# Weight rows of a streamed decoder step: one run of memory per partition, or two

**Profile.** How to read it: one execution, slowest core, us unless ns; L and a number is a source line. 1 busy time by engine, 2 the same in 40 slices (tenths; PEclk the granted TensorE clock), 3 DMA queues, 4 the chain that set the end, 5 groups by cost and what they waited for, 6 DMA issues and landing times.

```text
span 587.3 us, 6618 instructions; the slowest of 8 cores (585.5 to 587.3 us)
## 1 busy us (share of the span) xinstructions
PE 464.0 (79%) x2012; PEld 333.9 (57%) x2012; DVE 484.4 (82%) x462; ACT 398.9 (68%) x317; POOL 11.4 (2%) x28
## 2 busy tenths in 40 slices
PE   4699989888875977978767678877877788776884
PEld 4577857675434655656545456554655454444583
DVE  2766797999799999897888879888888877777796
ACT  4765785768696778566665766766767667576673
POOL 2020000100000000000000000000000000000000
PEclk9989987989995989779898997989989989889898
DMA  8999999999999999999999999999999999999991
GB/s 245 333 338 333 345 339 335 342 336 347 346 329 337 348 343 345 346 344 326 341 344 348 340 333 350 343 343 345 350 342 341 341 344 339 345 341 345 344 289 36
DMA packets 21077, 193.84 MB, mean 330 GB/s; under 512 B 2696, under 2 KB 2969, under 8 KB 4660
## 3 DMA queue, kind: packets, MB, share of 16 engines
q1 hardware_dynamic: 20740, 193.24, 96.5%
q0 software_dynamic: 304, 0.21, 0.1%
HBM read 192.85 MB, written 0.58 MB: 329 GB/s over the span
## 4 chain that ended last, share of the span: by engine, by line
DMA 45%; PE 19%; DVE 17%; issue 9%; ACT 8%; SPq 1%; DVEq 0%; ACTq 0%
DMA raw<-w_down 18%; DMA raw<-w_up 18%; DVE w_lo L884 13%; PE acc L377 7%; PE acc L378 7%; ACT w_hi L639 6%; DMA raw<-w_out 6%; DMA raw<-w_in 3%; PE acc L412 1%; PE acc L414 1%; PE acc L413 1%; DVE gate_y L1138 1%; PE tp L469 0%; DVE gate_y L1136 0%; PE tp L468 0%
## 5 line engine op out<-in xcount | busy, mean ns | idle before, releaser
L884 DVE TENSOR_TENSOR w_lo<-raw,w_hi 128x2048 fp32r<-128x2048 f32 x178 | 401.1, 2288 | 81.6 <-ACT w_hi L639 57.0
L639 ACT ACTIVATE w_hi<-raw 128x2048 fp32r<-128x2048 f32 x178 | 333.8, 1907 | 126.1 <-DMA raw<-w_up 54.0
L377 PE MATMUL acc<-w_hi,mix 128*112 128x512 f32 x416 | 181.3, 436 | 57.9 <-DVE w_lo L884 55.7
L378 PE MATMUL acc<-w_lo,mix 128*112 128x512 f32 x416 | 174.8, 420 | 0.0
L377 PEld LDWEIGHTS acc<-w_hi,mix 128*112 128x112 f32 x416 | 79.2, 190 | 105.3 <-issue 83.1
L378 PEld LDWEIGHTS acc<-w_lo,mix 128*112 128x112 f32 x416 | 79.7, 191 | 21.8
L377 PE MATMUL acc<-w_hi,h_st 128*112 128x512 f32 (+1 forms) x176 | 68.8, 401 | 27.8 <-DVE w_lo L884 26.1
L377 PE MATMUL acc<-w_hi,a 128*122 128x512 f32 (+1 forms) x144 | 60.6, 423 | 11.9 <-DVE w_lo L884 11.6
L378 PE MATMUL acc<-w_lo,h_st 128*112 128x512 f32 (+1 forms) x176 | 66.2, 386 | 0.0
L377 PEld LDWEIGHTS acc<-w_hi,h_st 128*112 128x112 f32 x176 | 32.7, 186 | 49.0 <-issue 42.2
L378 PE MATMUL acc<-w_lo,a 128*122 128x512 f32 (+1 forms) x144 | 58.7, 410 | 0.0
(11 more groups left out here) (146 smaller groups left out, 284.3 us busy)
## 6 DMA issues: line engine op xcount, KB each, us to landing
raw<-w_up SPq DMA_DIRECT2D x32, 2048.0 KB, 17.5
raw<-w_down SPq DMA_DIRECT2D x19, 2048.0 KB, 17.7
raw<-w_in SPq DMA_DIRECT2D x34, 1024.0 KB, 15.4
raw<-w_up SPq DMA_DIRECT2D x24, 1024.0 KB, 15.8
raw<-w_out SPq DMA_DIRECT2D x16, 1024.0 KB, 15.8
raw<-w_down SPq DMA_DIRECT2D x3, 1024.0 KB, 17.0
raw<-w_down SPq DMA_DIRECT2D x4, 512.0 KB, 16.7
raw<-w_down SPq DMA_DIRECT2D x4, 256.0 KB, 15.4
```

The costliest lines, as they stand in the source:

```text
L377: pe.matmul(bank, lhs, hi, start=first, stop=False)
L378: return pe.matmul(bank, lhs, lo, start=False, stop=last)
L639: act.activation(w_hi[:, p % HI, :], raw[:, p % RAW, :], ACT.Copy).then_inc(hi_done, 1)
L884: dve.tensor_tensor(w_lo[:, p % LO, :], raw[:, p % RAW, :], w_hi[:, p % HI, :].bitcast(F32), ALU.subtract).then_inc(lo_done, 1)
```

**Starting point.**

| | before |
|---|---|
| time, median of 3 (lowest to highest) | 589.87 us (588.86 to 589.97) |
| span of the profiled execution's slowest core | 587.3 us (all cores 585.5 to 587.3) |
| busy share of PE, DVE, ACT | 79%, 82%, 68% |
| mean granted TensorE clock, die 0 and die 1 | 0.931, 0.927 |
| read from HBM by one core | 192.85 MB |
| packets of SyncE's queue | 20740 |

**Reference program.**

```python
def block(x, ...):
    h = rmsnorm(x, g_mix_pre)
    p = h @ w_in                                  # 2048 x 4352
    ya, new_pool = pool_mixer(p[..., :o1], pool_prev, start, pool_w, pool_scale)
    yb, new_conv = short_conv_mixer(p[..., o1:o2], p[..., o2:o3], p[..., o3:o4], conv_prev, conv_w)
    yc, v_rows = sgu_mixer(p[..., o4:o5], p[..., o5:], sgu_norm, sgu_w, sgu_b)
    mix = jnp.concatenate([ya, yb, yc], axis=-1) @ w_out          # 2048 x 2048
    x = x + rmsnorm(mix, g_mix_post)
    f, new_ffn = conv_ffn(rmsnorm(x, g_ffn_pre), ffn_prev, ffn_up, ffn_conv_w, ffn_conv_b, ffn_down)
    x = x + rmsnorm(f, g_ffn_post)                # ffn_up 2048 x 11264, ffn_down 5632 x 2048
    return x, new_pool, new_conv, new_ffn, v_rows
```

**Patch.**

`SUBROWS = 2` cuts the row of each partition in two equal runs for all pieces up to 175: two of 4 KB for a single piece, two of 8 KB for a pair. Each transfer keeps its bytes, its place in the order, its wait and its buffer. In memory there are now 8 planes of 32 runs instead of 4 planes of 32 runs twice as long; the two runs of a partition lie one plane apart. Pieces 176 and on keep their layout. The host's `apart` lays the weights out to match.

```diff
--- before.py
+++ after.py
@@ -83,7 +83,7 @@
 HC = C // 2
 NB = ND + 1
 RAW, HI, LO = 8, 4, 3
-GROUP, PAIR_GROUP = 4, 4
+GROUP, PAIR_GROUP, SUBROWS = 4, 4, 2
 PAIRED, UNPAIRED = 74, (PIECES - 5) // 2 * 2
 
 
@@ -104,6 +104,10 @@
 K_ALL = K_SUM + NR
 
 
+def subrows(p):
+    return SUBROWS if p < UNPAIRED else 1
+
+
 def build():
     nc = bass.Bass("TRN2", target_bir_lowering=False)
 
@@ -144,11 +148,12 @@
 
     def interleaved(p):
 
-        return weights(p).rearrange("(h j g c) -> h g j c", h=2, j=GROUP, c=PIECE)[p % 2]
+        subs = subrows(p)
+        return weights(p).rearrange("(h j g c) -> h g j c", h=2, j=subs * GROUP, c=PIECE // subs)[p % 2]
 
     def interleaved_pair(p):
 
-        return weights(p).rearrange("(j g c) -> g j c", j=PAIR_GROUP, c=2 * PIECE)
+        return weights(p).rearrange("(j g c) -> g j c", j=SUBROWS * PAIR_GROUP, c=2 * PIECE // SUBROWS)
 
     def paired(p):
         return PAIRED <= p < UNPAIRED
@@ -1356,10 +1361,12 @@
         out = np.empty((len(w) // 2, 2 * P * PIECE), np.float32)
         for i in range(len(out)):
             if PAIRED <= first + 2 * i < UNPAIRED:
-                rows = w[2 * i:2 * i + 2].transpose(1, 0, 2).reshape(P // PAIR_GROUP, PAIR_GROUP, 2 * PIECE)
+                rows = w[2 * i:2 * i + 2].transpose(1, 0, 2).reshape(P // PAIR_GROUP, SUBROWS * PAIR_GROUP,
+                                                                     2 * PIECE // SUBROWS)
                 out[i] = rows.transpose(1, 0, 2).reshape(-1)
             else:
-                rows = w[2 * i:2 * i + 2].reshape(2, P // GROUP, GROUP, PIECE)
+                subs = subrows(first + 2 * i)
+                rows = w[2 * i:2 * i + 2].reshape(2, P // GROUP, subs * GROUP, PIECE // subs)
                 out[i] = rows.transpose(0, 2, 1, 3).reshape(-1)
         return out
```

**Forecast.** The prediction took memory traffic to bound the kernel, with the DMA engines busy all the time from 40 us on. It summed 589.9 + 1 (packets) - 2.7 (evener finish) = 588.2 us, 8 times in 10 between 583.5 and 594 us.

**Effect.** The kernel now needs 2.5% more time.

The kernel became slower: 603.84 us (603.17 to 607.12) against 589.51 us (588.86 to 589.97), ratio 1.0249 with a 95% interval of 1.0228 to 1.0271, or about 14.3 us.

A forecast was written before the change was run, and what follows sets the result against it.

The forecast's parts named there:

- The stream sets the time, and 1% of its rate is worth 5.4 us: From 40 us on: DMA engines always busy, only stream rate counts; 184.5 MB take about 539 us at 342.5 GB/s.
- A packet costs about 1 ns beyond its bytes, so 1,000 more are 1 us at the most: Split singles and pairs: 16,000 added packets, 1,000 for each engine, add 1 us at most if memory sets the rate.
- Shorter runs finish more evenly and give half a per cent of the rate: Split pieces: 4 KB runs let engines change planes twice as often and finish more evenly, an estimated gain of 2.7 us.
- The rival that was given for a slower kernel: Single pieces, 77.6 MB, lose 3% as short runs cost engines more: 597 us; slower by over 0.2% had chance 0.28.

**Why the prediction was wrong.**

**The main cause.** The kernel became 14.3 us slower (ratio 1.0249, interval 1.0228 to 1.0271) because its single pieces, 0 to 73, now come in 4 KB packets from the new layout, 8 planes of 32 runs. With these pieces alone split it took 599.65 us against 589.05, 10.6 us more. Two parts make up most of it:

- The start. With only pieces 0 to 17 split the kernel took 594.41 us against 589.6, 4.8 us more. Between 15 and 45 us the engines move 282 to 299 GB/s instead of 335 to 338. Here the layout counts too: in 4 planes of 64 runs instead of 8 planes of 32, 4 KB packets moved 317 to 324 GB/s, and with all single pieces laid out so the whole kernel took 595.81 us against 589.05, 6.8 us more instead of 10.6.
- The steady rate. From 45 to 160 us 4 KB packets move 328 to 331 GB/s instead of 340 (core 6), in each of three layouts, that of before among them. Two 4 KB packets keep an engine 395 ns where one of 8 KB kept it 381. The 56 single pieces from 18 on bring 56 x 128 / 16 = 448 more packets for each engine, and 448 x 14 ns = 6.3 us. With the 4.8 us of the start this makes 11.1 us, against 10.6 measured.

A third loss is in neither account. From 200 to 240 us, at the end of the single pieces, the DMA engines of the slowest core were only 93% busy and moved 299 GB/s; at the 333 GB/s that it had moved in the 40 us before, the same bytes would have taken 4 us less. On the average of the eight cores (322 against 331 GB/s) it is about 1 us. With the single pieces alone split the cores moved 304 to 335 GB/s there, with the 4 planes 334 to 337. What let the engines run out of transfers is not shown.

**The stream sets the time, and 1% of its rate is worth 5.4 us: right in the main.** The DMA engines were 98 to 100% busy at the start, 99 to 100% from 45 to 200 us and in the stage of the pairs, and the time followed the rate; the exception is the stretch from 200 to 240 us, with 93 to 100%. With only the first 18 pieces split, the 4.9 us that were lost by the 18th MB (66.0 us against 61.1) were still missing at the 182nd (569.0 us against 564.2). The Trainium skill, "DMA: Bandwidth & Descriptors", section "Where 436 GB/s comes from", puts the ceiling of the engines' way into SBUF at 435 GB/s and the share of memory for each of two streaming cores at about 358. The trace agrees with the first: 8 KB more cost an undisturbed packet 302 ns, which is 27.1 GB/s for one engine and 434 for 16. The stream itself, with all cores at work, ran at 340 to 343 GB/s, 4 to 5% below the second.

**A packet costs about 1 ns beyond its bytes, so 1,000 more are 1 us at the most: this step failed.** It was worked out from the stages with 8 KB and 16 KB packets, at 342 and 343 GB/s, and carried over to 4 KB. Its own sum was off too: 383 against 382 ns for 8 KB is what half a packet more costs, so these rows give about 2 ns for a packet and 2 us for 1,000. That slip is small; carrying the cost over to 4 KB is what failed. An undisturbed packet really has 7 to 9 ns of its own (159, 309 and 611 ns for 4, 8 and 16 KB). From 16 to 8 KB this was nearly hidden, as each packet waits some 70 ns for every 8 KB anyway, and these waits shrank with the packet: 382 ns against 380, or 3 ns for each added packet. From 8 to 4 KB it is not hidden: 14 ns for each added packet, 9 of them in the floor. The Trainium skill, "DMA: Bandwidth & Descriptors", section "Why small descriptors are slow (HBM only)", states a fixed overhead for each packet inside the engine. The floors of the trace agree that there is a fixed part, 7 to 9 ns here. For the pairs alone the small price came true: with only the pairs split the kernel took 589.77 us against 589.6, ratio 1.0010 (0.9991 to 1.0029). And the step priced packets only: that the new order of the rows costs something by itself, as at the start, had no term.

**Shorter runs finish more evenly and give half a per cent of the rate: this step failed, with its sign.** No row had shown such a gain, and without it the sum stood at 1 us slower. The traces show the opposite: from the first to the last of the 16 engines that share a single piece it took 6.9 us instead of 3.3 (pieces issued between 45 and 160 us), and the first 45 us were the worst of the stream.

**The rival that was given for a slower kernel**, that the single pieces lose 3% as 4 KB packets cost more than the step from 16 to 8 KB shows, was the right mechanism for the steady rate, and 3% is what the rate lost from 45 to 160 us. Its price, 597 us, was 7 us too small: it took 3% for all single pieces alike and so left out the start, where 11 to 16% were lost, and it left out what single pieces and pairs cost together. That the steady loss was the same 3% is partly luck, as no row gave this figure. The 277 GB/s near the end, where 4 and 2 KB packets land, had been put down mainly to a queue that runs dry.

**What stays open.** Single pieces alone cost 10.6 us and pairs alone nothing that can be measured (0.2 us), and both together 14.3. About 3.5 us are thus not explained by the sum of the parts, where each of the three differences is known to 1.1 to 1.3 us. Taking the mean of the eight cores in place of the slowest, the change costs some 13 us (599.2 against 586.1 to 586.3), single pieces alone 10.5 and pairs alone 0.6, so about 2 us are lost on all cores, and the rest is that the cores ended farther apart. In the window from 260 to 540 us the pairs moved 339 to 342 GB/s when split and 342 to 346 when they weren't and the single pieces were, which over 325 us could be 2 to 3 us, but those are single profiled executions. Nor is it shown what in the layout makes it slow. With 8 KB packets in 8 planes of 16 groups the kernel took 694.87 us and moved 232 to 240 GB/s, far worse than 4 KB packets in planes equally many and equally far apart. Which engine fetches which rows was not examined.

**What to carry to other kernels.**

Where the engines are busy all the time and the stream sets the end, don't extrapolate the cost of a packet from a size at which it is hidden. The floor of a packet has a constant beyond its bytes, and that is a first estimate for each added packet, no more: here it gave 7 ns from 16 to 8 KB, where 3 were measured, and 9 ns from 8 to 4 KB, where 14 were. Price the first fill of the ring by its own row, as a stream that sets the end didn't give back what it lost there. And take the order of rows in memory for a parameter of its own: one other order cost 106 us (694.87 against 589.05) at an unchanged packet size of 8 KB.

**What the runs showed of the hardware.**

- Floors of a packet from HBM to SBUF: 159 ns for 4 KB, 309 for 8 KB, 611 for 16 KB. With eight cores streaming, the means were 197.5 ns, 381 and 761.
- A stream of the same bytes in the same 8 KB packets fell from 338 to 341 GB/s to 226 to 264 (45 to 160 us, all cores) with another order of the rows in memory, while the engines counted as fully busy.
- The 16 engines of one 1 MB transfer ended 3.3 us apart (median, 45 to 160 us) with 8 KB packets in 4 planes, 6.9 us with 4 KB packets in 8 planes and 5.3 us in 4.
- Splitting slowed some cores more than others. Before, they took 585.5 to 587.3 us; after the change:

```profile
core: us from the first to the last instruction, mean granted TensorE clock
core 0: 596.2 us, clock 0.912
...
core 7: 602.6 us, clock 0.899
die 0 (median of its cores): 598.2 us, clock 0.898
die 1 (median of its cores): 600.4 us, clock 0.913
```

The slowest core ends 6.4 us behind the fastest, against 1.8 before, and the metric takes the slowest. In the four timed executions of the kernel after it was 4.2 to 10.1 us.
